# The last expert passes written out, and another order of the score products

## What was changed

After the loops, which end two passes earlier (VectorE's four), the last passes are written out. On TensorE the down-products of pass 49 stand ahead of the gate products of pass 50, and those of pass 50 ahead of the gate products of pass 51; the products of pass 50's rows stand between as fillers. VectorE keeps the hidden rows of pass 49 ahead of the copy of pass 50's gate/up weights. Nothing is gathered, transposed or copied for passes 52 and 53. `acc` lies in ring slots 0 and 5 instead of over the ring's start. VectorE adds the halves for all four tiles; the identity products go. `ADDED` is 3: tile 2 too is stored by POOL. For tile 3 the gain is multiplied while the root is on its way. The scores of s=1's 256 columns come first. `passes(k)` is the number of passes plus k in the semaphores' counts.

```diff
-ADDED = 2
+ADDED = 3
-        x1b = wring[:, 5 * EW:5 * EW + NT * D]...
+        acc = [wring[:, EW * s:EW * s + 2 * CW].rearrange("p (t n) -> p t n", t=NT) for s in (0, 5)]
+        x1b = wring[:, 2 * EW + 2 * CW:3 * EW].rearrange("p (t n) -> p t n", t=2)
@@ POOL
-            with pool.Fori(2, pairs, 2) as i:
+            with pool.Fori(2, last, 2) as i:
                 for q in range(2):
                     gather(i + (q + 2), q, i + (q + 2))
...
                     scatter(i + (q - 2), q, ysb[:, q], i + (q + 1))
+            for q in range(2):
+                n_landed = pool.snap(more * 32 + 16 * (LEAST - 1 + q))
+                pool.wait_ge(s_scat, n_landed)
+                n_set = pool.snap(more * 2 + (LEAST - 1 + q))
+                scatter(None, q, ysb[:, q], n_set)
@@ ScalarE, after the loop
-            keep_y(n_down, 1, n_scattered)
-            table_of(ACT.Sqrt)
+            keep_y(passes(NT - 1), 1, landed(-1))
+            scatter_index(more * 2 + (LEAST - 3), 1)
+            block_silu(0, passes(NT - 1))
+            copy_down(*down_weights(more * 2 + (LEAST - 2)))
+            keep_y(passes(NT), 0, landed(0))
+            copy_down(*down_weights(more * 2 + (LEAST - 1)))
+            block_silu(1, passes(NT))
+            table_of(ACT.Sqrt)
+            keep_y(passes(NT + 1), 1, landed(1))
@@ TensorE
-                for s, c0, n in ((0, 0, 512), (1, 0, 256), (1, 256, 512), (0, 512, 256)):
+                for s, c0, n in ((1, 0, 256), (0, 0, 512), (1, 256, 512), (0, 512, 256)):
...
+            def close_pass(k, q):
+                w = weights_of(more * 2 + (LEAST - 2 + k))
+                pe.wait_ge(s_hm, passes(NT - 1 + k))
+                turn_hidden(q)
+                if k == 1:
+                    fold(1, 0)
+                pe.wait_ge(s_hte, passes(NT - 1 + k))
+                pe.wait_ge(s_yev, passes(NT - 2 + k))
+                copied = pe.snap(more * 4 + (2 * LEAST - 1 + 2 * k))
+                down(copied, q, *w)
+
+            def last_pass(k, q):
+                w = weights_of(more * 2 + (LEAST - 2 + k))
+                pe.wait_ge(s_xte, passes(k - 1))
+                pe.wait_ge(s_w, w[0] + 2)
+                gate_up(passes(k - 2), q, w[1])
+
+            def fold(t, b):
+                for m in range(2):
+                    done = pe.matmul(place[t][:, 512 * m:512 * m + 512], owner[:, b, t, :],
+                                     ysb[:, b, 512 * m:512 * m + 512], start=(b == 0), stop=(b == 1))
+                if b:
+                    done.then_inc(s_fold, 1)
+
+            close_pass(-1, 1)
+            last_pass(0, 0)
+            close_pass(0, 0)
+            last_pass(1, 1)
+            pe.wait_ge(s_own, 1)
+            pe.wait_ge(s_yev, passes(NT))
+            fold(0, 0)
+            close_pass(1, 1)
+            fold(2, 0)
+            pe.wait_ge(s_yev, passes(NT + 1))
+            for t in range(NT - 1):
+                fold(t, 1)
+            fold(NT - 1, 0)
+            fold(NT - 1, 1)
@@ VectorE: gated(...) is the multiplication, keep_hidden(...) the copy to hTb, owners() the one-hots
+            for k in range(-4, 0):
+                q = k % 2
+                if k < -1:
+                    e, w0 = gate_up_weights(more * 2 + (LEAST + 1 + k))
+                    n_gathered = dve.snap(more * 64 + 32 * (LEAST + 2 + k + q))
+                    turn_block(1 - q, n_gathered)
+                gated(more * 2 + (LEAST + k), q, passes(NT + 1 + k), passes(NT + k))
+                if k > -4:
+                    keep_hidden(q, passes(NT + 2 + k), passes(NT + 1 + k))
+                if k < -1:
+                    dve.wait_ge(s_gu, passes(NT + 1 + k))
+                    copy_gate_up(e, w0)
+                if k == -4:
+                    keep_hidden(q, passes(NT + 2 + k), passes(NT + 1 + k))
+                if k == -2:
+                    owners()
...
             def finish(t):
...
+                if t < ADDED:
+                    dve.scalar_tensor_tensor(y, y, frst[:, t:t + 1], arow[:, 3], ALU.mult, ALU.mult).then_inc(s_fin, 1)
+                else:
+                    dve.wait_ge(s_x1b, 16 * (NT - ADDED))
+                    dve.scalar_tensor_tensor(y, acc[1][:, t, :], frst[:, t:t + 1], x1b[:, t - ADDED, :],
+                                             ALU.mult, ALU.add).then_inc(s_fin, 1)
-            add_sums(0)
-            for t in range(1, NT):
-                add_sums(t)
-                finish(t - 1)
-            finish(NT - 1)
+            for t in range(NT):
+                add_sums(t)
+            add_rows(0)
+            for t in range(1, NT):
+                add_rows(t)
+                finish(t - 1)
+            gain(NT - 1)
+            finish(NT - 1)
```

More of the change, by code:

```diff
@@ L636, in _ @@
                 pool.wait_ge(s_fin, t + 1)
[L637 to L638 removed]
+                pool.dma_start(out[0, t * P:(t + 1) * P, :], acc[0][:, t, :], accum_op=ALU.add).then_inc(s_out, 16)
+            n_gathered = pool.snap(more * 64 + 32 * LEAST)
             for q in range(2):
@@ L897, in keep_y, with block_silu @@
                 act.copy(ysb[:, q], pp[q]).then_inc(s_yev, 1)
+            def block_silu(q, products):
+                act.wait_ge(s_gu, products)
+                act.activation(sg, pp[2][:, 512 * q:512 * q + F], ACT.Silu).then_inc(s_sil, 1)
             def open_pass(p, q):
@@ L919, in _ @@
             close_pass(1, 1, w)
-            with act.Fori(2, pairs, 2) as i:
+            more = act.snap((extra + 3) // 4)
+            last = act.snap(more * 2 + (LEAST - 2))
+            with act.Fori(2, last, 2) as i:
                 for q in range(2):
@@ L1301, in _ @@
             pe.wait_ge(s_tab, 1)
-            nb = pe.value_load(ntab[0:1, 0:1], min_val=E, max_val=MAXB - 1)
-            pairs = pe.snap((nb + 1) // 2)
+            extra = pe.value_load(ntab[0:1, 0:1], min_val=0, max_val=MAXB - 1 - E)
+            more = pe.snap((extra + 3) // 4)
+            last = pe.snap(more * 2 + (LEAST - 2))
             def open_pass(p, q, w):
@@ L1323, in _ @@
             full_pass(1, 1, w0, w1)
-            with pe.Fori(2, pairs, 2) as i:
+            with pe.Fori(2, last, 2) as i:
                 before = weights_of(i - 1)
@@ new lines, in passes @@
+            def passes(k):
+                return pe.snap(more * 2 + (LEAST + k))
+            def close_pass(k, q):
[8 more added lines that the diff above has]
+                down(copied, q, *w)
@@ L1736, in _ @@
-            for t in range(NT):
-                last = dve.tensor_scalar(owned[:, 2 * t:2 * t + 2], slots, cst[:, C_HALF:C_HALF + 1],
-                                         FAR + 1 - t * P, ALU.subtract, ALU.add)
-            then(last)
-            for t in range(NT):
-                for b in range(2):
-                    last = dve.tensor_scalar(owner[:, b, t, :], cst[:, C_LO:C_LO + P],
-                                             owned[:, 2 * t + b:2 * t + b + 1], None, ALU.is_equal)
@@ L1744, in _, with passes @@
-            last.then_inc(s_own, 1)
+                    keep_hidden(q, i + (q + NT + 2), i + (q + NT + 1))
+            def passes(k):
+                return dve.snap(more * 2 + (LEAST + k))
+            for k in range(-4, 0):
[14 more added lines that the diff above has]
+                    owners()
```

135 lines of the change are left out of this document (59 added, 76 removed).

## What the kernel has to compute

```python
hx = modulate(rmsnorm(x, g_pre_mix), sh_a, sc_a)         # context likewise
q, k, v = rope2d(hx @ w_in ...)                          # 4 heads, two score terms of 64 each
a = softmax(q1 @ k1) - lam * softmax(q2 @ k2)            # 512 queries, 768 keys
x = x + g_a * rmsnorm(concat(a @ v, pool) @ w_out, g_post_mix)
h = modulate(rmsnorm(x, g_pre_ffn), sh_f, sc_f)
scores = sigmoid(h @ w_router)                           # 64 experts, 8 picked of 4 of 8 groups
y = sum over the 8 picked experts of weight * (silu(h @ wg[e]) * (h @ wu[e])) @ wd[e]
y = y + shared expert(h)
out = x + g_f * rmsnorm(y, g_post_ffn)
```

## The kernel as it stood

| | us |
|---|---|
| median of 3 runs (lowest, highest) | 1021.25 (1016.97, 1022.26) |
| the profiled execution | 1022.52 |
| its span, first to last instruction | 1020.3 |
| TensorE busy | 950.8 |
| VectorE / POOL / ScalarE busy | 518.9 / 390.9 / 330.8 |
| mean granted clock | 0.981 |

### Its profile

How to read it: one execution, slowest core, us unless ns; L and a number is a source line. 1 busy time by engine, 2 the same in 40 slices (tenths; PEclk the granted TensorE clock), 3 DMA queues, 4 the chain that set the end, 5 groups by cost and what they waited for, 6 DMA issues and landing times.

```text
span 1020.3 us, 13916 instructions
## 1 busy us (share of the span) xinstructions
PE 950.8 (93%) x4003; PEld 393.8 (39%) x4004; DVE 518.9 (51%) x697; ACT 330.8 (32%) x594; POOL 390.9 (38%) x299
## 2 busy tenths in 40 slices
PE   3899999999999989989999899995999999999696
PEld 1644444566555543323333233332333333333232
DVE  1347878777166944435455335443445445445245
ACT  4212221577245512223322232322222323322232
POOL 0313331000000044554556545555365565555520
PEclk9999999999999999999999999998999999999799
DMA  9955451540325977999999999999999999999937
GB/s 369 353 196 206 178 210 45 189 195 1 124 82 197 357 259 313 395 380 376 381 280 362 406 377 372 381 351 361 393 380 353 373 342 372 381 349 357 361 108 222
DMA packets 62669, 298.04 MB, mean 292 GB/s; under 512 B 14590, under 2 KB 15586, under 8 KB 34609
## 3 DMA queue, kind: packets, MB, share of 16 engines
q1 hardware_dynamic: 42850, 260.11, 64.5%
q0 software_dynamic: 18736, 35.41, 14.4%
q10 hardware_dynamic: 1056, 2.18, 0.6%
HBM read 282.15 MB, written 38.27 MB: 314 GB/s over the span
## 4 chain that ended last, share of the span: by engine, by line
DMA 44%; PE 44%; SPq 4%; issue 3%; DVE 3%; ACT 1%; POOL 0%; ACTq 0%; POOLq 0%; DVEq 0%
DMA wring<-in_w_e_down 32%; PE psum L1002 12%; PE psum L1250 10%; DMA wring<-in_w_e_up 7%; PE psum L1262 3%; PE psum L1040 3%; PE psum L1093 3%; PE psum L1073 3%; DMA heads<-in_w_ada 3%; PE psum L1064 2%; SPq L475 2%; PE psum L1212 2%; SPq L451 2%; PE psum L978 2%; DMA acc<-expert_sums 1%
## 5 line engine op out<-in xcount | busy, mean ns | idle before, releaser
L1250 PE MATMUL psum<-wring,xres 128*64 (+1 forms) x1664 | 379.0, 609 | 33.6 <-DVE wring L1704 31.5
L586 POOL DMA_INDIRECT xg<-h_rows,gidx x216 | 243.9, 1129 | 223.5 <-ACT gidx L839 144.0
L1250 PEld LDWEIGHTS psum<-wring,xres 128*64 128x64 f32 x1664 | 117.9, 140 | 256.5 <-issue 251.3
L1262 PE MATMUL psum<-wring,rows 128*64 x416 | 187.0, 592 | 1.9 <-ACT rows L835 1.9
L1262 PE MATMUL psum<-rows 128*64 128x512 f32 x416 | 187.1, 592 | 0.0
L1708 DVE STREAM_TRANSPOSE xres<-xg 128x1024 f32<-128x1024 f32 x53 | 108.5, 2047 | 151.4 <-DMA xg<-h_rows,gidx 148.9
L1704 DVE COPY wring<-wring 128x1536 f32 x106 | 125.8, 1229 | 45.4 <-SPq L464 43.7
L593 POOL DMA_INDIRECT expert_sums<-xres,sidx x50 | 87.7, 1753 | 84.2 <-DMA expert_sums<-xres,sidx 77.8
L897 ACT COPY xres<-psum 128x1024 f32<-128x1024 f32 x52 | 52.6, 1012 | 173.7 <-PE psum L1262 103.5
L835 ACT COPY rows<-wring 128x1024 f32 x104 | 103.6, 1046 | 2.6 <-SPq L468 1.8
L1262 PEld LDWEIGHTS psum<-wring,rows 128*64 128x64 f32 x416 | 56.9, 137 | 120.2 <-issue 120.2
(11 more groups left out here) (258 smaller groups left out, 865.9 us busy)
## 6 DMA issues: line engine op xcount, KB each, us to landing
wring<-in_w_e_gate SPq DMA_DIRECT2D x64, 1024.0 KB
wring<-in_w_e_up SPq DMA_DIRECT2D x64, 1024.0 KB
wring<-in_w_e_down SPq DMA_DIRECT2D x64, 1024.0 KB
ring<-in_w_ada SPq DMA_DIRECT2D x20, 1024.0 KB, 4.8
ring<-in_w_in SPq DMA_DIRECT2D x3, 2048.0 KB, 25.5
heads<-in_w_ada SPq DMA_DIRECT2D x4, 1024.0 KB, 22.9
ring<-in_w_out SPq DMA_DIRECT2D x1, 4096.0 KB, 13.7
acc<-expert_sums SPq DMA_DIRECT2D x8, 512.0 KB, 8.0
```

The source lines that it names most:

```text
L586: pool.indirect_dma_start(xg[q][:, 256 * s:256 * s + 256], None, hrows, bass.IndirectOffsetOnAxis(gidx[:, q, s:s + 1].bitcast(U32), 0), bo ...
L1250: last = pe.matmul(pp[2][SUB * g:SUB * g + SUB, 512 * q:512 * q + 2 * F] .rearrange("p (u f) -> p u f", u=2), xT[:, q, k, SUB * g:SUB * g ...
L1262: last = pe.matmul(pp[q][SUB * g:SUB * g + SUB, 512 * m:512 * m + 512], hTb[:, j, SUB * g:SUB * g + SUB], cur_d[:, j, 512 * m:512 * m + 51 ...
```

## Expected

Expert weights were taken to bind until about 973 us, then TensorE until 985.8, then the sums. Score order 3.7 plus end 4.1 gave 7.8 us: profiled 1022.5 to 1014.7, median 1021.25 to 1013.5; range 1008 to 1019.5, forecast alone 1011 to 1016.5.

## On the chip

Faster: a run takes 0.92% less time than it did.

Median 1010.53 us (1009.45 to 1010.9, 4 runs) against 1021.75 (1016.97 to 1023.14, 4 runs) of the kernel before beside it: ratio 0.9908, 95% interval 0.9889 to 0.9927 (these medians alone give 0.989, or 11.2 us). In two later comparisons the ratio was 0.9935 (0.992 to 0.995) and 0.9929 (0.9905 to 0.9954), and the medians differ by 6.8 and 8.2 us: about 7.5 us faster. The profiled execution takes 1010.79, its mean granted clock is 0.979. In the rows of after, L1267 is the gate/up products, L1279 the down-products, L1370 the products of the last rows, L837 and L1740 the copies of down and gate/up weights, L898 the copy of the down-products, L590 the scatter, L545 and L546 the loads of the sums, L1812 the addition of halves, L1816 of rows, L1057 the scores, L1081 `attend`.

What follows compares the result with a forecast made beforehand.

Steps and rivals of the forecast that it cites:

- Score order: Attention stage: s=1's 256 columns first removes 0.23 us of idle array half in each of 16 units, 3.7 us gained.
- Down-products of pass 49: TensorE runs them from 957.5 to 961.0, inside the wait for pass 50's weights: 3.46 us hidden.
- Scatters: End, POOL: pass 48's lands at 976.8, pass 49's leaves at 976.9, lands at 982.3 against 991.2; sums ready at 998.3.
- TensorE's price at pass 50: Down-products wait for late weights until 977.0, about 5 us idle, 1.6 us charged for cold clock; row products ready at 1000.2.
- what would prove it wrong: At the end: additions opening on the sums, not the row products, or pass 51's gate products starting no later.
- The last stretch: From 1000.2, VectorE's additions and finishes take 12.4 us, to 1012.6; with the stores the span ends at 1016.2.
- The split: Whole kernel: 3.7 us gained by the score order in attention plus 4.1 us at the end, 7.8 us in all.
- The end's 4.1: Span's end moves from 1020.3 to 1016.2, 4.1 us gained; bounds 0 to 7.3 us.
- rival A: Late weights land early or clock holds, scores give 3.7 to 5: 9.5 to 12.3 us gained, 1009 to 1011.7; chance 0.17.
- Rival C: Attention scores give nothing, since the loop with ScalarE takes up the 0.23 us: 1017.2; chance 0.08.
- B: End: both TensorE steps cold and pass 48's scatter late, so only the scores gain: 1017.5; chance 0.13.
- D: Last passes: fetching code that runs once, behind full DMA engines, delays passes 50 and 51: slower, 1028; chance 0.07.

Runs made afterwards that it cites:

- copy_first: The changed kernel with ScalarE's copy of the down weights ahead of the step that waits for the scatter, in every loop pass: 1011.04 us, 0.9941 of before.
- after_again: The changed kernel run once more as it is: 1010.71 us, 0.9935 of before.
- early_rows: The changed kernel with tile 0's row products added ahead of the last halves of the sums: 1012.16 us, 0.9916 of before.
- score_only: The kernel before with the new score order alone: 1012.53 us, 0.9926 of before.
- tail_only: The changed kernel with the old score order: 1018.53 us against 1019.18 of before, ratio 0.9989.
- after_third: The changed kernel as it is, a third time: 1011.46 us, 0.9929 of before.
- score_only_again: The kernel before with the new score order alone, run a second time: 1012.14 us, 0.9925 of before.
- score_split: The kernel before with the first 512-column score product cut into two of 256, s=1's 256 between them: 1012.82 us, 0.9951 of before.
- early_rows_added2: The changed kernel with tile 0's row products added ahead of the last halves and tile 2 stored by SP: 1008.38 us, 0.9886 of before.
- added2: The changed kernel with tile 2 stored by SP instead of POOL's accumulating store: 1010.16 us, 0.9937 of before.

## Review

### Why the prediction was right in sum and wrong in its parts

1. **Score order: mechanism right, size off.** 3.7 us were forecast and 5.3 came. The term took only the 0.23 us for which one half of the array stood idle; a unit gained 0.33. The missing 0.10 is the new start behind the wait. In before the last product's two instructions, which start behind it, take 0.70 us together (206.71 to 207.41). In after the group that ends the unit, a last 512 and the same two, takes 0.60 (205.40 to 206.00):
```profile
206.71 0.70 PE L1040 MATMUL psum<-heads 64*128 64x256 f32 x2
```
```profile
205.40 0.60 PE L1057 MATMUL psum<-heads 64*128 64x512 f32 x3
```
With the wait gone no product pays that start, and `attend` follows 1.49 us after the unit's start (205.92 less 204.43) instead of 1.83 (before: 207.34 less 205.51).
2. **Down-products of pass 49: order right, cover wrong.** They were forecast 14.35 us behind pass 49's start, warm and free. They come 17.5 behind it, begin at the low clock and take 5.4 us, since their weights' copy is queued behind ScalarE's wait for a scatter. On the path this costs nothing (copy_first), though gate products of pass 50 now start 22.8 us behind pass 49's (19.5 forecast), by TensorE's own order and not by their weights (copied by 953.3 + 2.4).
3. **Scatters: the step that failed.** That pass 49's scatter can't leave before the one ahead has landed was in the working, with one landing of 10.1 us. What was not: several of them already run back to back, 10.3 to 10.9 us each plus about 0.9 between, where a pass takes 10.9, so their lag behind the passes grows. The term that was off is pass 48's departure: 966.66, so 23.5 us behind pass 49's start, read off one profile. In the other thirteen profiles it is 25.2 to 27.7, with the old end too (26.2 to 27.0), so it isn't the new end's doing; with a single profile of before no run tells it from chance. Pass 49's left 36.7 us behind pass 49's start, not 33.75; the sums were ready at 57.1, not 55.15, and their first load went out 6.4 us earlier than before, not some 9.
4. **TensorE's price at pass 50 was not paid in this execution.** Down-products of pass 50 were forecast 33.85 us behind pass 49's start, after about 5 us of idle time, and cold. They came at 33.2, but with pass 50's gate products late as well TensorE was busy from 952 on, but for 1.11 us ahead of the turn and 1.70 ahead of the down-products, and its clock was back at 1.00 from 957. Row products for tile 0 were ready at 54.6 (985.84 and eight instructions of 0.44 us), not 57.05. In after_again, the same program, part of the forecast wait is there: TensorE stands 2.83 us for ScalarE's copy, which itself waited 2.75 for SP, the clock falls, and the down-products take 5.35 us instead of 3.65:
```profile
965.11 0.64 PE L1279 MATMUL psum<-wring,rows 128*64 x1 [2.83 <-ACT rows L837]
```
```profile
967.00:969.00 2.00, 2.00 (x8) 0.70 (x6) 0.44 (x3) 0.00 (x0) 0.00 (x0) 0.50 0.04 10
```
There too the row products (55.4) were ready before the sums (57.4). Gate products of pass 51 started later than before in all three profiles of after (34.6 to 37.3 us behind pass 49's, 33.2 before), as forecast.
5. **So the additions opened on the sums**, which the prediction named as what would prove it wrong. In seven of seven profiles with the new end as it is, or with only its copies, stores or TensorE order altered, that was so, with the row products ready 1.1 to 2.6 us ahead. In early_rows they would have been 0.3 us ahead (996.2, and the sums at 996.4 by the estimate above). The opening itself was forecast 57.05 us behind pass 49's start and came at 57.1 in this profile: that is luck, since it came from the other side.
6. **The last stretch.** VectorE's part took 11.9 us (991.90 to 1003.84), forecast 12.4. The last store took 4.7 instead of 2.6, so from VectorE's end to the span's end it was 5.2 us, not 3.6. (In the forecast's sum tile 3's store lands 0.4 us later than its terms give; tile 2's is the later one, so nothing hangs on it.)
7. **The split.** 3.7 + 4.1 were forecast; 5.3 + 2.3 are what profiles show. The end's 4.1 was reckoned from the profile of before with the longest end (77.2 us; its three like took 74.4 to 75.8), so 1.6 us of it, by the mean of the four, is put down here to that one execution. The scores brought 1.6 more than forecast and the end 1.8 less, and the two errors cancelled: the sum is right by luck. The measured median, 1010.53, lies below the forecast's own 1011 to 1016.5 and in rival A's 1009 to 1011.7. A's terms are there in part (scores above 3.7, the clock held at pass 50), but a held clock earned nothing, since the additions opened on the sums, and 3.9 us of that comparison's profiles are chance; against the two later comparisons the gain is the forecast's. Rival C, no gain from the scores, is excluded by score_only; of B, "only the scores gain" was nearly true but with the larger size. D, slower by code fetched once, is excluded by the time. The chain shows no such stop: its longest piece of issue is 0.70 us, in POOL's last scatter; off the chain, ScalarE's copy at 966.69 has 1.62 us of issue ahead of it, whose cause is open.

What stays open is what the new end is worth. By time it is 0.65 us (tail_only against before), 0.7 (after_third against score_only_again) and 2.1 (after_again against score_split), none clear of noise; by profile it is 2.3 between means that nearly touch. Nor do the stage's 5.3 us account for all of the 6.7 and 7.5 us that score_only gained, though score_split, with the same stage, gained 4.7. No run here separates these.

### What to carry to other kernels

Where products on different rows of the array run side by side, put the one whose signal is waited for ahead of the long ones, and price the wait by the whole unit's period, with the new start behind it, not by the idle half alone. Before moving work on TensorE, find the slowest chain of serial steps beside it, here accumulating scatters one behind the other: follow it back several links, and look at how its lag grows from pass to pass. And take an end's length, and each departure that a sum starts from, out of more than one execution.

### What was not expected of the hardware

An accumulating scatter took 8.9 to 11.4 us from issue to landing while weights were loading (the chain of after, 726 to 961 us), 8.15 at their end (962.16), and 4.97 when they were done (971.45). A plain store of 512 KB by SP took 4.3 to 5.2 us beside POOL's accumulating store of the same size (the eight profiles with three such stores of POOL), 3.5 and 3.7 when POOL's was nearer its end (early_rows_added2, added2), and 2.6 behind it (these two and before). Down-products after 6.58 us of idle time began at the low clock, 1.11 us for an instruction, and were at 0.59 by 956.3. In after_again, after 2.83 us, the first took 0.64 and those from 966.24 on 1.06: the clock fell only once work had begun again.
